# Column groups of the modulation's matmuls: one for each block of the contraction instead of one for each quarter of the output

**Profiler page.** One profiled execution on the slowest core, in us unless ns is written; L12 is line 12 of the kernel. 1 busy time (PEld: TensorE's weight loads), 2 busy tenths in 40 slices (PEclk: granted clock), 3 DMA queues, 4 the chain that ended last, 5 costly groups with the idle time before them and its releaser, 6 DMA issues. The chain is left out here.

```text
span 1988.4 us, 30863 instructions
## 1 busy us (share of the span) xinstructions
PE 1921.9 (97%) x12773; PEld 1758.4 (88%) x12773; DVE 1051.8 (53%) x1637; ACT 806.7 (41%) x1295; POOL 108.2 (5%) x88
## 2 busy tenths in 40 slices
PE   7999989999999999999998899899999999999997
PEld 6999758999999999999996588799898988989885
DVE  2632675432232222346236754577676766768677
ACT  4321364432211222242213643555565655556564
POOL 2000000100000000110000001020000000002210
PEclk8999999999999999999998999999999999999999
DMA  8425101124231432305252010577776776768862
GB/s 345 181 79 212 54 1 68 60 96 169 87 117 43 182 115 75 117 22 191 72 206 52 1 39 32 164 221 225 235 244 213 220 226 215 231 214 262 295 198 64
DMA packets 91281, 290.46 MB, mean 146 GB/s; under 512 B 12820, under 2 KB 21396, under 8 KB 91136
## 3 DMA queue, kind: packets, MB, share of 16 engines
q1 hardware_dynamic: 84416, 270.15, 40.5%
q0 software_dynamic: 6720, 18.28, 2.8%
HBM read 281.97 MB, written 12.26 MB: 148 GB/s over the span
## 5 line engine op out<-in xcount | busy, mean ns | idle before, releaser
L1664 DVE TENSOR_TENSOR w_lo<-raw,w_hi 128x1024 fp32r<-128x1024 f32 x394 | 488.3, 1241 | 429.5 <-ACT w_hi L1200 418.4
L1200 ACT ACTIVATE w_hi<-raw 128x1024 fp32r<-128x1024 f32 x394 | 414.6, 1053 | 370.1 <-PE ps L679 179.3
L679 PE MATMUL ps<-a_hi,w_hi 128*128 128x320 f32 x1728 | 400.0, 313 | 9.1 <-DVE a_lo L1669 6.9
L679 PE MATMUL ps<-a_lo,w_hi 128*128 128x320 f32 x1728 | 394.2, 309 | 0.0
L679 PE MATMUL ps<-a_hi,w_lo 128*128 128x320 f32 x1728 | 394.0, 309 | 0.0
L1017 PE MATMUL ps<-hg,w_hi 128*128 128x416 f32 x1232 | 379.2, 365 | 0.8 <-DVE hg L2026 0.8
L1018 PE MATMUL ps<-hg,w_lo 128*128 128x208 f32 x1232 | 318.5, 259 | 0.0
L679 PEld LDWEIGHTS ps<-a_hi,w_hi 128*128 128x128 f32 x1728 | 287.2, 188 | 19.3 <-issue 14.7
L679 PEld LDWEIGHTS ps<-a_hi,w_lo 128*128 128x128 f32 x1728 | 289.5, 188 | 0.0
L679 PEld LDWEIGHTS ps<-a_lo,w_hi 128*128 128x128 f32 x1728 | 289.3, 188 | 0.0
L1018 PEld LDWEIGHTS ps<-hg,w_lo 128*128 128x128 f32 x1232 | 234.3, 190 | 0.5
(11 more groups left out here) (230 smaller groups left out, 2062.4 us busy)
## 6 DMA issues: line engine op xcount, KB each, us to landing
raw<-gu_w SPq DMA_DIRECT2D x220, 512.0 KB
raw<-moe_down_w SPq DMA_DIRECT2D x88, 512.0 KB
ada_raw<-ada_w SPq DMA_DIRECT2D x21, 2048.0 KB, 7.8
raw<-in_w SPq DMA_DIRECT2D x48, 512.0 KB
raw<-down_w SPq DMA_DIRECT2D x22, 512.0 KB
raw<-out_w SPq DMA_DIRECT2D x16, 512.0 KB
ada_pro<-ada_w SPq DMA_DIRECT2D x2, 2048.0 KB, 18.4
y_rows<-ey POOLq DMA_DIRECT2D x7, 512.0 KB, 3.7
```

Source lines behind the costliest of these rows:

```text
L679: ins = nc.tensor.matmul(out[:, hf, 0:HALF], w, o[:, hf * HALF:(hf + 1) * HALF], start=f, stop=e)
L1200: nc.scalar.activation(w_hi[:, s, :], raw[:, n % RAW, :], ACT.Copy).then_inc(hi_done, 1)
L1664: nc.vector.tensor_tensor(w_lo[:, s, :], raw[:, n % RAW, :], w_hi[:, s, :].bitcast(F32), ALU.subtract)\
```

**Old kernel.**

| | before |
|---|---|
| time, median of 3 | 1990.26 us (1988.58 to 1992.04) |
| profiled execution: its own time / its span | 1990.26 us / 1988.4 us |
| TensorE matmul busy | 1921.9 us (97%), 12773 instructions |
| TensorE weight load busy | 1758.4 us (88%) |
| VectorE busy | 1051.8 us (53%) |
| ScalarE busy | 806.7 us (41%) |
| mean granted clock of TensorE | 0.989 |

**Reference program.**

```python
def modulation(cond, w_ada, b_ada):
    m = jax.nn.silu(cond) @ w_ada + b_ada
    return jnp.split(m[:, None, :], N_MOD, axis=-1)
...
def trunk_layer(x, cond, k_ctx, v_ctx, lam_init, w_ada_l, b_ada_l, g_mix, g_ffn,
                w_in_l, lambda_l, subln_l, conv_l, w_out_l, ffn):
    shift1, scale1, gate1, shift2, scale2, gate2 = modulation(cond, w_ada_l, b_ada_l)
    h = rms_norm(x, g_mix) * (1 + scale1) + shift1
    mo, k, v = mixer(h, w_in_l, lambda_l, subln_l, conv_l, w_out_l, lam_init, k_ctx, v_ctx)
    x = x + gate1 * mo
    h = rms_norm(x, g_ffn) * (1 + scale2) + shift2
    x = x + gate2 * ffn(h)
    return x, k, v
...
```

**Change tried.** The four column groups now take the four blocks of a quad, and not four quarters of the output. So a weighing is 8 matmuls of 512 columns, two halves of 1024 outputs, where it was 16 of 256, and leaves four partial sums of 1024 columns each on the four groups of partitions, where it left four finished quarters of 256 columns. `mrow` is 1024 columns wide instead of 256. `fold` becomes 128x2 and adds the four partial sums; a turn is 8 matmuls that move 2 columns, where it was 2 that moved 8. In the prologue the last quad is loaded in two halves of the columns, ScalarE copies each half as it is done, and the second turn waits for each half. One semaphore, `half_rows`, is new.

```diff
--- before.py
+++ after.py
@@ -133,7 +133,6 @@
              ("rows", 1, 1), ("turn", 1, 0)]
 ADA_BLOCK = {("rows", 0): 1, ("rows", 1): 2, ("turn", 0): 3, ("turn", 1): 3, ("norm", 0): 4, ("spread", 0): 4}
 QUAD = 4
-QCOLS = D // 4
 
 FILL = {"sums": 9, "spread": 5, "blocks": 13, "mask": 4, "ranks": 22, "gather": 4, "rows": 7}
 
@@ -287,7 +286,7 @@
         idn = sb("idn", [P, P])
         cond = sb("cond", [P, KB, 2])
         cs = sb("cs", [P, KB, 32])
-        fold = sb("fold", [P, 8])
+        fold = sb("fold", [P, 2])
         bada = sb("bada", [P, LAYERS, 6 * KB])
         mods = sb("mods", [P, LAYERS, 6 * KB, 2])
         gains = sb("gains", [P, LAYERS, 2, KB, 2])
@@ -353,7 +352,7 @@
         att = ada_raw[:].rearrange("p a b -> p (a b)")[:, 0:HEADS * T].rearrange("p (h t) -> p h t", h=HEADS)
         lq = pr[:].rearrange("p a b c -> p (a b c)")[:, HEADS * T:].rearrange("p (l c) -> p l c", l=LAYERS)
 
-        mrow = pT[:].rearrange("p a b -> p (a b)")[:, 0:QCOLS]
+        mrow = pT[:].rearrange("p a b -> p (a b)")[:, 0:D]
         with ExitStack() as ffn:
             act_hi = sb("act_hi", [P, FB, T], F32R, c=ffn)
             act_lo = sb("act_lo", [P, FB, T], F32R, c=ffn)
...
@@ -558,8 +558,8 @@
             sp.dma_start(ada_pro[:, 1], quad(0, 1, 0)).then_inc(pro_full[1], 16)
             for hf in range(2):
 
-                two = slice(2 * hf, 2 * (hf + 1))
-                sp.dma_start(ada_pro[:, 2, two, :], quad(0, 1, 1)[:, two, :]).then_inc(pro_full[2 + hf], 16)
+                cols = slice(512 * hf, 512 * (hf + 1))
+                sp.dma_start(ada_pro[:, 2, :, cols], quad(0, 1, 1)[:, :, cols]).then_inc(pro_full[2 + hf], 16)
             n, u = 0, 1
             late = [(gffn, g_ffn), (gfin, g_fin), (subg, subln), (convw, conv_w), (cos_s, cos), (sin_s, sin),
                     (wr, router_w), (iot, iota), (bel, below)]
@@ -731,13 +731,14 @@
 
             def weigh_conditions(src, g, q, first, last, arrived=()):
 
-                for k in range(QUAD):
-                    if arrived and k % 2 == 0:
-                        pe.wait_ge(arrived[k // 2], 16)
-                    for j in range(4):
-                        ins = nc.tensor.matmul(ps[32 * j:32 * (j + 1), g % 4, 0, 0:QCOLS], cs[:, QUAD * q + k, :],
-                                               src[:, k, j * QCOLS:(j + 1) * QCOLS], start=first and k == 0,
-                                               stop=last and k == QUAD - 1)
+                for hf in range(2):
+                    if arrived:
+                        pe.wait_ge(arrived[hf], 16)
+                    for j in range(QUAD):
+                        ins = nc.tensor.matmul(ps[32 * j:32 * (j + 1), g % 4, hf, :], cs[:, QUAD * q + j, :],
+                                               src[:, j, hf * 512:(hf + 1) * 512], start=first, stop=last)
+                    if arrived and hf == 0:
+                        ins.then_inc(half_rows, 1)
                 ins.then_inc(mm_done, 1)
 
             def keep_busy(g, count):
@@ -745,12 +746,14 @@
                 for _ in range(count):
                     nc.tensor.matmul(ps[:, g % 4, 1, 0:P], ones[:], ones[:], start=True, stop=True)
 
-            def turn_rows(g, count, bank=0):
+            def turn_rows(g, count, halves=False):
 
                 pe.wait_ge(row_done, count)
                 open_block(g)
-                for c in range(QCOLS // P):
-                    ins = nc.tensor.matmul(ps[:, g % 4, bank, 8 * c:8 * (c + 1)], mrow[:, c * P:(c + 1) * P], fold[:],
+                for j in range(KB):
+                    if halves and j == KB // 2:
+                        pe.wait_ge(row_done, count + 1)
+                    ins = nc.tensor.matmul(ps[:, g % 4, int(halves), 2 * j:2 * j + 2], mrow[:, j * P:(j + 1) * P], fold[:],
                                            start=True, stop=True)
                 ins.then_inc(mm_done, 1)
 
@@ -792,7 +795,7 @@
                             norm_spread(0)
                         else:
                             pe.wait_ge(fold_ready, 1)
-                            turn_rows(g, grp + 1, grp)
+                            turn_rows(g, grp + 1, grp == 1)
                     u = 1
                 else:
                     norm_sums(2 * l)
@@ -806,7 +809,7 @@
                     kind, j = item[0], item[1]
                     if kind == "ada":
                         if item[1] == "turn":
-                            turn_rows(g0 + b, item[2] + 1)
+                            turn_rows(g0 + b, item[2] + 2)
                         else:
                             open_block(g0 + b)
                             pe.wait_ge(ada_full, 16 * (u + 1))
@@ -938,7 +941,7 @@
                         g = g0 + DENSE_BLOCKS[0][i]
                         if item[0] == "ada":
                             if item[1] == "turn":
-                                turn_rows(g, item[2] + 1)
+                                turn_rows(g, item[2] + 2)
                             else:
                                 open_block(g)
                                 pe.wait_ge(ada_full, 16 * (u + 1))
@@ -1239,8 +1242,12 @@
 
             def take_rows(grp, g0):
 
-                nc.scalar.activation(mrow, ps[:, (g0 + ADA_BLOCK["rows", grp]) % 4, 0, 0:QCOLS], ACT.Copy)\
-                    .then_inc(row_done, 1)
+                nc.scalar.activation(mrow.rearrange("p (a b) -> p a b", a=2),
+                                     ps[:, (g0 + ADA_BLOCK["rows", grp]) % 4, :, :], ACT.Copy).then_inc(row_done, 1)
+
+            def take_half_rows(grp, g0, hf):
+                nc.scalar.activation(mrow[:, 512 * hf:512 * (hf + 1)],
+                                     ps[:, (g0 + ADA_BLOCK["rows", grp]) % 4, hf, :], ACT.Copy).then_inc(row_done, 1)
 
             act.wait_ge(cond_in, 16)
             act.wait_ge(cs_clear, 1)
@@ -1255,8 +1262,10 @@
                     act.wait_ge(mm_done, ROWS_FIRST[1] + 1)
                     take_rows(0, g0)
                     act.wait_ge(mm_done, q0 + ADA_FIRST.index(("turn", 0, 0)) + 1)
+                    act.wait_ge(half_rows, 1)
+                    take_half_rows(1, g0, 0)
                     act.wait_ge(mm_done, ROWS_FIRST[3] + 1)
-                    take_rows(1, g0)
+                    take_half_rows(1, g0, 1)
                     split_hi(0, 0)
                     split_hi(1, 0)
                 else:
@@ -1717,10 +1726,10 @@
 
                 dve.wait_ge(mm_done, q + 1)
                 mine = mods[:, l, grp * KB:(grp + 1) * KB, :]
-                col = ps[:, g % 4, bank, 0:2 * KB].rearrange("p (c j z) -> p j c z", j=4, z=2)
-                bias = bada[:, l, grp * KB:(grp + 1) * KB].unsqueeze(2).broadcast_to([P, KB, 2])
-                link(nc.vector.tensor_tensor(mine.rearrange("p (j c) z -> p j c z", c=2), col,
-                                             bias.rearrange("p (j c) z -> p j c z", c=2), ALU.add))
+                col = ps[:, g % 4, bank, 0:2 * KB].rearrange("p (c j) -> p c j", j=2)
+                link(nc.vector.tensor_tensor(
+                    mine, col,
+                    bada[:, l, grp * KB:(grp + 1) * KB].unsqueeze(2).broadcast_to([P, KB, 2]), ALU.add))
                 dve.sem_inc(blk_free, 1)
                 if (l, grp) == (1, 5):
                     dve.sem_inc(gate_set, 1)
@@ -1738,10 +1747,11 @@
                     return
 
                 dve.wait_ge(mm_done, q + 1)
+                rows = mrow.rearrange("p (a b) -> p a b", a=2)
                 if q_ == 0:
-                    link(nc.vector.tensor_copy(mrow, ps[:, g % 4, 0, 0:QCOLS]))
+                    link(nc.vector.tensor_copy(rows, ps[:, g % 4]))
                 else:
-                    link(nc.vector.tensor_tensor(mrow, mrow, ps[:, g % 4, 0, 0:QCOLS], ALU.add))
+                    link(nc.vector.tensor_tensor(rows, rows, ps[:, g % 4], ALU.add))
                 dve.sem_inc(blk_free, 1)
                 if q_ == 1:
                     dve.sem_inc(row_done, 1)
@@ -1764,8 +1774,9 @@
 
             nc.vector.memset(cs[:], 0.0).then_inc(cs_clear, 1)
             dve.wait_ge(consts_in, 16 * 3)
-            nc.vector.tensor_copy(fold[:].rearrange("p (j z) -> p j z", z=2),
-                                  idn[:].rearrange("p (j r) -> p j r", r=32)[:, :, 0:2]).then_inc(fold_ready, 1)
+            link(nc.vector.tensor_tensor(fold[:], idn[:, 0:2], idn[:, 32:34], ALU.add))
+            link(nc.vector.tensor_tensor(fold[:], fold[:], idn[:, 64:66], ALU.add))
+            nc.vector.tensor_tensor(fold[:], fold[:], idn[:, 96:98], ALU.add).then_inc(fold_ready, 1)
             for l in range(LAYERS):
                 if l == 0:
                     n0, q0, g0 = AT[l, "ada"]
@@ -1775,7 +1786,7 @@
                     modulation(l, 0, g0 + ADA_BLOCK["turn", 0], q0 + ADA_FIRST.index(("turn", 0, 0)))
 
                     def first_gains():
-                        dve.wait_ge(row_done, 2)
+                        dve.wait_ge(row_done, 3)
```

(1 more changed line is left out.)

**After the run.** Run time went up by 1.1%.

The changed kernel takes 2014.51 us (median of 4; 2011.88 to 2015.34) against 1989.42 us before: a ratio of 1.0114 with a 95% interval of 1.0096 to 1.0134. These medians are not the whole: the result lists 37 executions of the changed kernel, from 2006.01 to 2020.85 us with a median of 2011.51 us. So it is slower by 22 to 25 us. The profiled execution of the first measurement took 2009.5 us of its own, with a span of 2007.4 us; it is 5 us shorter than the median, and its rows show 19.0 us of the difference.

A forecast was written before the change was run, and what follows sets the result against it. TensorE was taken to set the time where the change acts, with VectorE's added work hidden. Turns +14.4 us, prologue +1.4 and +0.2 us, weighing about 0: sum +16 us, forecast 2006 us, range 2001 to 2011.

The forecast's parts named there:

- the longer turns: Turning rows on TensorE: 8 matmuls with weight loads instead of 2, +1.44 us each, ten in busy stretches, +14.4 us.
- VectorE's wider copies: Row copies on VectorE grow from 0.42 to some 1.2 us, 20 times, hidden in its slack: no added time.
- TensorE's clock: TensorE from 62 to 170 us: busy for all 108.00 us at full granted clock; no clock loss put in the sum.
- the prologue: Ahead of layer 0: longer first turn delays the last weighing 1.4 us, last ScalarE copy +0.2 us; second turn hidden.
- The weighing: Weighing a quad on TensorE: 8 matmuls of 512 columns for 16 of 256, same 4096 columns; 0 or a few hundredths saved.
- the rival: Number of records sets weighing's pace: 0.95 us less each, 20 times, 19 us saved, 1987 us; chance of faster 0.04.

The follow-up runs named there:

- the second measurement: The changed kernel run once more without any edit, beside the kernel before (1989.10 us): 2014.22 us, ratio 1.0122 (1.0102 to 1.0143).

**Why the prediction was wrong.**

The prediction forecast 16 us more, and 22 to 25 were measured. Its main term, the longer turns, held: 13.4 us measured for 14.4 put. Two steps failed: that VectorE's wider copies are hidden everywhere, and that TensorE's clock stays at its upper level when the turns grow longer. The 1.6 us that it put on the prologue, the steps ahead of layer 0, were not found either; that they and the 1.0 us too much on the turns brought its sum 2.6 us nearer to the measured time was luck.

**The turns: right, slightly too large.** A turn brings the weighed rows onto the partitions; it has 16 weight loads of 128x128 where it had 4. The prediction put 0.12 us on each of the 12 added, 1.44 us a turn, from four loads taken with their start. Measured between the products around it, a turn takes 1.34 us more (0.66 to 2.00 us), 0.112 us for each load added; ten turns are 13.4 us. This is the main cause of the slowdown. The dense stage shows it alone: it grew from 486.1 to 491.3 us, as four turns of 1.34 us and eight weighings give. With the turns alone made long in the kernel before (each of their matmuls done four times), that stage took 491.4 us and the kernel 2010.01 us, against 1991.06 us beside it. The Trainium skill, "TensorE: Matmul & The Clock Gate", section "LDWEIGHTS (loading the stationary operand)", says that a load's time goes by its columns, columns / 1.2 in ns, which is 107 ns for 128. The trace comes close to it, with 112 ns for each load added, though only 2 columns are moved behind each; the measured pace decides.

**The weighing: right.** It was put at no change, since the columns stay 4096. It takes 2.23 us where it took 2.25, although its records were halved, so the rival falls that the number of records sets its pace and half of them take half the time. With long turns and wide copies, but the old weighing, the kernel took 2010.36 us, as slow as the changed one within the intervals.

**The copies on VectorE: a step that failed.** The prediction said that the copies and adds of the rows grow from 0.42 to 1.2 us and stay in VectorE's slack. The size was right (1.22 us). The slack was read at a turn that stands behind a full block of products, some 7 us long. One of the three turns in each input projection stands behind a block of transposes of 0.77 us, and there the turn waits 0.80 us for the add. That is 1.6 us for the two projections. With wide copies alone in the kernel before, both waits appeared, and layer 1's projection took 187.8 us instead of 187.0.

**The granted clock: the other step that failed.** The prediction read a clock of 1.00 in the kernel before, rightly, and took it as given for the changed one. In the changed kernel the clock fell from its upper level (2.4 GHz) to its lower one (1.2 GHz) inside an input projection, in layer 1 in one profile and in layer 0 in the other, each time while the turn that follows a weighing and the transposes was under way; one fall cost 1.6 us, the other 3.3 us. With long turns alone it fell in both projections, with a wait of only 0.24 us ahead of the turn; with wide copies alone, a wait of 0.80 us but a short turn, it did not fall. With the two turns moved behind a full block it fell at neither, whether in the changed kernel or in the kernel before with long turns. In all, of 8 places with the long turn behind the transposes, in four profiles, 5 fell, and of 8 places with a short or a moved turn, in four other profiles, none. So by these profiles the long turn in that place brings the fall, though not in each execution. The Trainium skill, "TensorE: Matmul & The Clock Gate", section "What's actually happening", says that the throttled state is the default and that activity releases it; in the trace TensorE waited for 0.24 to 0.80 us ahead of a turn at which the clock fell, and else did a weighing of 1.9 us, five transposes in 0.77 us and the turn of 1.9 us or more. Which part of that brought the clock down, no run here shows.

**The prologue: not seen.** The prediction put 1.6 us on the steps ahead of layer 0, for a longer first turn and a longer last copy. The longer first turn is in the trace (1.86 us of weight loads where there were 0.52), but the first product starts at 42.26 us against 42.58. Kernels with the same prologue differ by 1.4 to 1.6 us (42.58 and 43.98, 42.26 and 43.81), as the clock's falls lie elsewhere in it, so the term is lost in that spread.

**What adds up and what stays open.** Turns 13.4, waits 1.6 and weighing -0.4 us give 14.6 us. The lower clock of the whole run accounts for a good part of the rest: over the six executions of the second measurement the mean granted clock was 0.9837, against 0.9875 in eleven of the kernel before, and (1 - 0.9837) x 2014 less (1 - 0.9875) x 1991 is 8 us of TensorE time. That is an upper bound, since a lower clock costs nothing while TensorE waits. Among the 37 executions of the changed kernel those at a mean clock of 0.989 took 2006.01 to 2009.85 us and those at 0.979 took 2016.79 and 2020.85 us, some 10 us for 0.010; by that, an estimate, the lower clock is worth 4 us. So 18.6 to 22.6 of the 25 us of the second measurement are accounted for.

The two profiles show where the rest of their time lies. The three stages with modulation work grew by 16.7 of 19.0 us in the first and by 18.6 of 25.2 us in the second. The others hold none of that work but for the prologue (42.58 us before, 42.26 and 43.81 us after). In the first profile most of their growth is between layer 0's input projection and the dense SwiGLU (157.2 to 159.4 us), where the granted clock was 0.96 instead of 0.98. In the second, 5.3 of 6.6 us are in the stage of layer 1's experts and the end, 763.2 us at a clock of 0.98 against 757.9 us at 0.99; that stage took 756.9 us in the first profile. So the clock falls in stages that the change does not touch as well, in the kernel before too, and not in the same ones each time.

Whether the change makes it fall more often there stays open. Moving only the two turns brought the time of the changed kernel down to 2005.54 us, and the mean clock back to 0.9875, as high as before. But in the kernel before with long turns the same move left the ratio where it was (1.0089 and 1.0087, each to within 0.0024).

**What to carry to other kernels.**

A float32 matmul that moved 2 columns cost its two weight loads here, 0.112 us each, so packing partial sums to be folded later costs as many matmuls as the stationary tile has blocks of 128 columns: count loads, not columns, where few columns move. Whether longer work on another engine is hidden has to be read at each place where it occurs, above all at the one with the shortest work between; a mean of the stage hides it. And where several stretches of thin work would stand in a row on TensorE, look at the granted clock behind them.

**What the runs showed of the hardware.**

The granted clock fell with TensorE idle for next to no time: with long turns in the kernel before, 16 weight loads and matmuls of 8 columns behind a weighing and five transposes, with a gap of only 0.24 us, were followed by 4 us at a mean clock of 0.57. The same gap and the same work with a turn of 4 loads, in the kernel before, left the clock at 1.00; so did a wait of 0.80 us with that short turn. It is also not the same in each execution: of two profiles of the changed kernel one fell in layer 0 and one in layer 1.
